# Moving the modulation tiles of the second layer, in a two-layer encoder

### What does this kernel compute?

```python
for l in range(DEPTH):                       # DEPTH = 2, SEQ = 256, D_MODEL = 1024, float32
    mod = silu(c) @ ada_w[l] + ada_b[l]
    sh1, sc1, g1, sh2, sc2, g2 = split(mod, 6)
    h = rmsnorm(x, norm_mix_g[l]) * (1.0 + sc1) + sh1
    if l % 2 == 0:
        mixed = concat(hgrn2(h @ even_w_in), neighbourhood_attention(...)) @ even_w_out
    else:
        z = h @ odd_w_in                     # 1024 x 5120
        mixed = concat(dilated_attention(z[..., :n_c]), multiscale_pool(z[..., n_c:])) @ odd_w_out
    x = x + g1 * mixed
    h = rmsnorm(x, norm_ffn_g[l]) * (1.0 + sc2) + sh2
    x = x + g2 * conv_ffn(h, ffn_w_up[l], ..., ffn_w_down[l])
return rmsnorm(x, final_norm_g)
```

### What was edited?

Three things change. In the odd projection VectorE splits the next unit first and takes the tiles afterwards. Tiles 24 to 31 move from the second up projection to the second down projection: SyncE's queue fetches them, one behind each of the loads 1 to 8, and VectorE adds each behind a split; the second up projection becomes a loop. In the dilated attention ScalarE takes the exponential ahead of the copy of the turned probabilities, VectorE scales step s - 4 ahead of shifting step s (it scaled s - 3 after shifting s), and the output turns come a step later on TensorE and ScalarE.

```diff
-LAST_TILES = tuple(range(4, 20, 2))
+LAST_TILES = (0, 1, 1, 1, 1, 1, 1, 1, 1, 0, 0)
 # SyncE
             def late_tile(j):
-                k, q = j // 3, j % 3
+                k, q = (j // 3, j % 3) if j < 24 else (j - 24, 3)
                 sp.wait_ge(ada_used, ADA3 + j - 1)
                 sp.dma_start(ada_raw[:, j % 2, :], ada_w[1, ...]).then_inc(late_landed[j % 2], 16)
...
             up(1, UP1)
-            down(1, DN1)
+            j = 24
+            for u in range(N_DN):
+                load(0, DN1 + u, ffn_w_down[1].rearrange("(u k p) n -> u p k n", p=P, k=2)[u])
+                for _ in range(LAST_TILES[u]):
+                    late_tile(j)
+                    j += 1
 # GpSimd
-            for j in range(24, 32):
-                pool.wait_ge(ada_used, ADA3 + j - 1)
-                k = j - 24
-                pool.dma_start(ada_raw[:, j % 2, :], ada_w[1, k * P:(k + 1) * P, 5120:6144]).then_inc(last_landed[j % 2], 16)
 # VectorE, second layer's FFN
-                    for u in range(N_UP):
-                        up_step(False)(0, first_up + u)
-                        if u in LAST_TILES:
-                            late_tile(24 + LAST_TILES.index(u))
-                stream(dve, first_down, N_DN if l == 0 else N_DN - SPLIT, 4, lambda i, n: split_lo(i, n + SPLIT))
+                    stream(dve, first_up, N_UP, 4, up_step(False))
...
+                    j = 24
+                    for u in range(N_DN):
+                        if u < N_DN - SPLIT:
+                            split_lo(0, first_down + u + SPLIT)
+                        for _ in range(LAST_TILES[u]):
+                            late_tile(j)
+                            j += 1
 # VectorE, odd projection
             for p in range(N_OI):
                 for s in BESIDE.get(p, ()):
                     dilated(s)
+                split_lo(0, OI + p + SPLIT)
                 for _ in range(LATE_TILES[p]):
                     late_tile(j)
                     j += 1
-                split_lo(0, OI + p + SPLIT)
 # dilated attention, VectorE: the block that scales now stands ahead of the one that shifts
-                base, r = STEPS, s - 3
+                base, r = STEPS, s - 4
 # dilated attention, ScalarE: the exponential now stands ahead of the copy
-                if s >= 5 and s % 2:
-                    j = (s - 5) // 2
+                if s >= 7 and (s - 6) % 2:
+                    j = (s - 6) // 2
 # dilated attention, TensorE
-                if s >= 5 and s % 2:
-                    j = (s - 5) // 2
+                if s >= 6 and s % 2 == 0:
+                    j = (s - 6) // 2
...
-            dilated(STEPS + 2)
-            dilated(STEPS + 3)
+            for s in range(STEPS + 2, STEPS + 6):
+                dilated(s)
```

More of the change, by code:

```diff
@@ L254, in encoder @@
         late_landed = [sem(f"late_landed{i}") for i in range(2)]
-        last_landed = [sem(f"last_landed{i}") for i in range(2)]
         ada_used, acc_zeroed, mod_summed, mod_ready = sem("ada_used"), sem("acc_zeroed"), sem("mod_summed"), sem("mod_ready")
@@ L659, in dilated @@
             def dilated(s):
-                base, r = STEPS, s - 2
+                base = STEPS
+                if s < STEPS:
+                    act.wait_ge(shifted, base + s + 1)
+                    nc.scalar.activation(cs[s % 4], cs[s % 4], ACT.Exp, bias=stat[:, s % 4, 1:2],
+                                         accum_out=stat[:, s % 4, 2:3]).then_inc(exp_done, 1)
+                r = s - 2
                 if 0 <= r < STEPS:
@@ L713, in _ @@
             nc.scalar.activation(h_hi[:, 4:8, :], work[:, 4:8, :], ACT.Copy).then_inc(h_hi_ready, 1)
-            for s in range(BESIDE_ENDS, STEPS + 4):
+            for s in range(BESIDE_ENDS, STEPS + 7):
                 dilated(s)
@@ L717, in _ @@
                     preload(ACT.Sqrt)
-                if s in (12, STEPS + 3):
-                    half = 0 if s == 12 else 1
+                if s in (14, STEPS + 6):
+                    half = 0 if s == 14 else 1
                     act.wait_ge(out_placed, STEPS // 2 + 4 * (half + 1))
@@ L985, in out_projection @@
                         split_lo(0, n + SPLIT)
[L987 to L1001, removed]
             def ffn(l, first_up, first_down, idx):
@@ L1038, in ffn @@
                 else:
-                    for u in range(N_UP):
-                        up_step(False)(0, first_up + u)
-                        if u in LAST_TILES:
-                            late_tile(24 + LAST_TILES.index(u))
-                stream(dve, first_down, N_DN if l == 0 else N_DN - SPLIT, 4, lambda i, n: split_lo(i, n + SPLIT))
-                if l == 1:
+                    stream(dve, first_up, N_UP, 4, up_step(False))
+                if l == 0:
+                    stream(dve, first_down, N_DN, 4, lambda i, n: split_lo(i, n + SPLIT))
+                else:
+                    j = 24
[5 more added lines that the diff above has]
+                            j += 1
                     keep_mods(4, 8, aux[:, 1])
@@ L1064, in _, with late_tile @@
                                                       a.rearrange("p (b r) -> p b r", r=RES)))
-            def dilated(s):
-                base, r = STEPS, s - 3
[L1068 to L1073, removed]
+            def late_tile(j):
+                k, q = (j // 3, j % 3) if j < 24 else (j - 24, 3)
+                dve.wait_ge(ada_used, ADA3 + j - (0 if j > 24 else 1))
+                dve.wait_ge(late_landed[j % 2], 16 * (j // 2 + 1))
+                sums = mod_acc[:, q * 1024:(q + 1) * 1024]
+                if k == 0:
+                    ins = dve.tensor_scalar(sums, ada_raw[:, j % 2, :], cact[:, 0:1], None, ALU.mult)
+                else:
+                    ins = dve.scalar_tensor_tensor(out=sums, in0=ada_raw[:, j % 2, :], scalar=cact[:, k:k + 1], in1=sums,
+                                                   op0=ALU.mult, op1=ALU.add)
+                ins.then_inc(ada_used, 1)
+            def dilated(s):
+                base, r = STEPS, s - 4
                 if 0 <= r < STEPS:
@@ L1082, in dilated @@
                                       stat[:, r % 4, 3:4], None, ALU.mult).then_inc(out_taken, 1)
+                if s < STEPS:
+                    dve.wait_ge(scored, base + s + 1)
+                    if s >= 4:
+                        dve.wait_ge(turned, base + s - 3)
+                    link(dil_shift(s))
+                    dve.tensor_reduce(stat[:, s % 4, 1:2], cs[s % 4], AX_X, ALU.max, negate=True).then_inc(shifted, 1)
             dve.wait_ge(s_odd, 32)
@@ L1091, in _ @@
                     j += 1
-                split_lo(0, OI + p + SPLIT)
             mixed_lo(MIX_AT[1] + 1, slice(4, 8))
-            for s in range(BESIDE_ENDS, STEPS + 3):
+            for s in range(BESIDE_ENDS, STEPS + 4):
                 dilated(s)
```

### What did one profiled run look like?

The page is one execution under the profiler, slowest core; times in us unless marked ns, Lnnn a source line. Parts: engine busy times, 40 slices in busy tenths (PEclk is TensorE's granted clock), DMA queues, the critical chain, the costliest instruction groups (busy, mean ns, idle before and its releaser), DMA issues.

```text
span 896.0 us, 16790 instructions
## 1 busy us (share of the span) xinstructions
PE 796.3 (89%) x6581; PEld 753.6 (84%) x6581; DVE 594.7 (66%) x856; ACT 424.0 (47%) x665; POOL 66.2 (7%) x72
## 2 busy tenths in 40 slices
PE   3499998977889999999976667999899899999996
PEld 3399995666879999999976667999778899999995
DVE  3966777788668999754473334876535878887444
ACT  4344474314246666653343222544534666666332
POOL 0200117000200000000000000620000000000000
PEclk9799996596989999999988888999899999999998
DMA  9999894303438998655614455665505378865501
GB/s 363 340 275 322 276 305 153 106 24 124 141 95 246 290 286 264 204 212 199 223 51 162 163 170 178 230 225 203 171 1 141 107 218 245 244 217 189 195 39 48
DMA packets 160052, 171.24 MB, mean 191 GB/s; under 512 B 5178, under 2 KB 142339, under 8 KB 158979
## 3 DMA queue, kind: packets, MB, share of 16 engines
q1 hardware_dynamic: 153667, 147.50, 51.8%
q0 software_dynamic: 6336, 23.07, 7.2%
HBM read 169.50 MB, written 1.05 MB: 190 GB/s over the span
## 4 chain that ended last, share of the span: by engine, by line
PE 73%; DVE 15%; DMA 8%; issue 2%; ACT 1%; SPq 1%; DVEq 0%; POOLq 0%; ACTq 0%
PE acc L1119 46%; PE big L1119 13%; DMA ada_raw<-in_ada_w 7%; DVE w_lo L752 4%; DVE mod_acc L821 2%; DVE qk L306 2%; PE big L1278 2%; PE aux L1179 1%; PE acc L1283 1%; DVE mod_acc L999 1%; PE big L1393 1%; PE aux L1255 1%; DVE mod_acc L762 1%; DVE work L795 1%; DVE rstd L783 1%
## 5 line engine op out<-in xcount | busy, mean ns | idle before, releaser
L1119 PE MATMUL acc<-h_hi,w_hi 128*128 128x256 f32 x1248 | 358.6, 287 | 36.2 <-DVE w_lo L752 17.5
L1119 PE MATMUL acc<-h_lo,w_hi 128*128 128x256 f32 x1248 | 354.3, 284 | 0.0
L1119 PE MATMUL acc<-h_hi,w_lo 128*128 128x256 f32 x1248 | 354.1, 284 | 0.0
L752 DVE TENSOR_TENSOR w_lo<-w_raw,w_hi 128x1024 fp32r<-128x1024 f32 x220 | 266.3, 1235 | 106.4 <-ACT w_hi L498 106.3
L1119 PEld LDWEIGHTS acc<-h_hi,w_hi 128*128 128x128 f32 x1248 | 244.0, 195 | 39.5 <-issue 19.8
L498 ACT ACTIVATE w_hi<-w_raw 128x1024 fp32r<-128x1024 f32 x220 | 224.5, 1050 | 94.2 <-PE big L1119 62.4
L1119 PEld LDWEIGHTS acc<-h_lo,w_hi 128*128 128x128 f32 x1248 | 244.0, 195 | 0.3
L1119 PEld LDWEIGHTS acc<-h_hi,w_lo 128*128 128x128 f32 x1248 | 243.6, 195 | 0.0
L1119 PE MATMUL big<-hid_hi,w_hi 128*128 (+1 forms) x352 | 97.5, 277 | 0.0
L1119 PE MATMUL big<-hid_lo,w_hi 128*128 (+1 forms) x352 | 97.2, 276 | 0.0
L1119 PE MATMUL big<-hid_hi,w_lo 128*128 (+1 forms) x352 | 97.2, 276 | 0.0
(11 more groups left out here) (191 smaller groups left out, 887.5 us busy)
## 6 DMA issues: line engine op xcount, KB each, us to landing
w_raw<-in_ffn_w_up SPq DMA_DIRECT2D x88, 512.0 KB, 5.0
ada_raw<-in_ada_w POOLq DMA_DIRECT2D x44, 512.0 KB, 5.9
w_raw<-in_ffn_w_down SPq DMA_DIRECT2D x44, 512.0 KB, 4.0
w_raw<-in_odd_w_in SPq DMA_DIRECT2D x40, 512.0 KB, 4.6
ada_raw<-in_ada_w SPq DMA_DIRECT2D x36, 512.0 KB, 5.7
w_raw<-in_even_w_in SPq DMA_DIRECT2D x32, 512.0 KB, 6.3
ada_first<-in_ada_w SPq DMA_DIRECT2D x5, 1024.0 KB, 8.0
w_raw<-in_even_w_out SPq DMA_DIRECT2D x8, 512.0 KB, 5.7
```

What stands on the lines that cost most here:

```text
L752: dve.tensor_tensor(w_lo[:, n % SPLIT, part], w_raw[:, n % RAW, part], w_hi[:, n % SPLIT, part].bitcast(F32), ALU.subtract).then_inc(s_lo, 1)
L1119: ins = pe.matmul(dst, lhsT, rhs, start=start and n == 0, stop=stop and n == 2, skip_group_check=True)
```

### How fast was the old version?

| | before |
|---|---|
| median of 3 runs | 897.63 us (895.3 to 906.74) |
| profiled execution, its time and its span | 897.63 us, 896.0 us |
| mean granted TensorE clock | 0.925 of full speed |
| TensorE busy | 796.3 us, 89% |
| VectorE busy | 594.7 us, 66% |
| ScalarE busy | 424.0 us, 47% |
| GpSimd busy | 66.2 us, 7% |
| one half of a unit rounded on ScalarE (mean) | 1050 ns |
| one half of a unit split on VectorE (mean) | 1235 ns |
| one tile added on VectorE (mean, L999) | 1326 ns |

### What was expected?

Two stretches were to decide: waits on tile transfers in the odd projection and SyncE's queue in the second down projection. 897.6 - 39 (odd projection) - 1 (attention) + 30 (down projection) = 888 us, range 873 to 903.

### Did it help?

The edit cost 3.7% of the run time.

The changed kernel takes 933.08 us (927.31 to 936.39, 4 runs) against 897.68 us: 1.037 times the time of before, 95% interval 1.028 to 1.046. Its profiled execution, a fifth one (938.17 us), spans 936.5 us.

The account below looks back on a forecast made before the run.

Parts of the forecast that it names:

- The odd projection's first units: Odd projection, units 1 to 8: with the split first, 11.6 us per unit falls to 6.4 to 7; 39 us gained.
- The deeper attention pipeline: Dilated attention: the new order on VectorE, ScalarE and TensorE gains 1 us at most.
- The second down projection: Tiles 26 to 31 ahead of weight loads 4 to 9 in SyncE's queue: six rounds cost 25 us, 30 us lost altogether.
- The forecast round: Second down projection: split, tile, transfer and split form one round of about 10 us where PE needs 5.5.
- The sum behind the last tile: End of the second down projection: the last modulation sum, now behind tile 31, adds about 5 us.
- The slower end that the prediction named: Odd projection transfer-bound at 9 us per unit, saving only 21 us; down rounds 12 us: about 917 us; slower 0.07.

### Why was the prediction wrong?

The forecast was 888 us, a little faster; the changed kernel took 933 us, 3.7% slower. The main cause is two closed rounds that the change made, chains of waits in which each engine waits for the next and the last for the first: one through VectorE in the dilated attention, +31.0 us, and one through SyncE's queue in the second down projection, +38.4 us. Together they are nearly twice the gain of 37.4 us in the odd projection. Had the attention gained its 1 us, this gain and the loss in the down projection would have left about the time of before; the 31 us decide. Of the two losses 46.0 us are idle time of TensorE; the other 23.4 us are the same matmuls taking longer, at a granted clock of 0.86 to 0.91 where it had been 0.96 to 1.00.

- **The odd projection's first units, forecast 39 us gained: right in mechanism, and in size partly by luck.** The tile's addition stood ahead of the split that frees the next load, so each unit paid a whole tile transfer. The stretch up to the first attention scores went from 94.2 to 56.8 us, and with nothing but the split moved ahead of the tiles the kernel took 868.5 us, 3.1% less than before. The 39 us were eight units going from 11.6 to between 6.4 and 7 us. But the stretch that was read, 465 to 557 us, holds nine units (434 matmuls in the trace, 48 to a unit), so 10.3 us each, and they went to 5.4 to 6.9 us. The old pace was read too slow and the new one forecast too slow, and the two errors offset each other.
- **"The deeper attention pipeline gives 1 us at most": the step that failed.** It cost 31.0 us (18.3 up to the pooling, 12.7 behind it). The change is called deeper, but only the producer was moved: VectorE scales step s - 4 at its step s, where it used to be done with it one step earlier, while TensorE still asks for the scaling of step s - 4 before its value product in step s. The slack of one step was used up. VectorE comes to the scaling behind a tile and a split that wait for the end of TensorE's previous unit, so unit, rounding, split, tile and scaling stood in one round of 9.6 us or more, where a unit with its attention step took 7.8 us. TensorE's wait for the scaled output rose from 0.3 to 20.3 us. With the scaling alone put back at its old place 25.3 of the 31.0 us returned (911.0 us in all); what holds the other 5.7 us stays open. The prediction gave no working for this term: it did not compare, step by step, when VectorE now delivers and when TensorE asks.
- **The two parts of the change met.** The attention's new order by itself cost 14.6 us and the earlier split by itself next to nothing; together they cost 31. Moving the tile behind the split, which brought the gain, also put the tile's 1.2 us between the split and the scaling: the round was 8.4 us with the new order alone and 9.6 us or more with both. Pricing each part against the kernel before could not show that.
- **The second down projection, forecast 30 us lost: right in mechanism, too small in size; it lost 38.4.** Each weight load stood in SyncE's queue behind a tile's transfer, and that behind a wait for an earlier tile's addition. With the same tiles fetched through GpSimd's queue the stage went from 100.9 to 69.9 us, so the queue's order alone was 31 us. The forecast round was about 10 us and measured 11.3, because it counted one half of the split: the load's two halves were waited for together, so behind the first rounding of 1.06 us both halves of the split, 0.98 and 1.22 us, lay in the round. The sum behind the last tile, forecast at 5 us, kept 7.5 us with the tiles on GpSimd's queue: 4.7 us of waiting, and 2.7 us because the sum and the unit behind it ran at a lower clock.
- **The second up projection, for which the forecast had no term, took 126.0 us for 121.6.** That is not the change: with the same loop it took 121.5 us where the tiles came by GpSimd's queue and 122.3 us where the scaling was put back.
- **The slower end that the prediction named**, about 917 us, had the odd projection bound by transfers at 9 us per unit and down rounds of 12 us. The first units ran at 5.4 to 6.9 us and the rounds took 11.3; it was from the tenth unit on, and by a wait on VectorE, that units took 9.6 us or more.

The Trainium skill, page "DMA: Bandwidth & Descriptors", section "Issuing engines are not separate DMA queues", says that transfers started by different engines run on the same 16 DMA engines, and that starting them on several engines saves only the time it takes to start them. The measurement here differs, and it decides: fetching the tiles from GpSimd gave back 31 us in this stage. SyncE's waits for the tiles' additions, 70.8 us of them, no longer stood ahead of the weight loads, and a load landed 4.0 us after its issue instead of 5.4.

### What carries over to other kernels?

When a stage of a pipeline is moved a step later on one engine, list for the consumer which step it asks for and when; a pipeline is deeper only if the consumer's wait moves too, and otherwise the slack is spent. A transfer that waits for the consumer of an earlier one must not stand ahead of loads that do not need that wait: SyncE worked its list in order here, and the tiles' waits cost 5 to 6 us in each of six units. Price the parts of a change together, along the order in which each engine meets them, since a part that is free by itself may lengthen a round that another part closes.

### What did the runs show of the hardware that was not expected?

Splits and tile additions on VectorE took up to 2.4 times their time while GpSimd ran its pooling sums. The timeline of VectorE in the changed kernel, around the middle of GpSimd's work (which runs from 535.1 to 553.7 us):

```profile
530.72 1.28 DVE L1064 SCALAR_TENSOR_TENSOR mod_acc<-ada_raw,cact,mod_acc 128x1024 f32<-128x1024 f32 x1
...
539.03 3.01 DVE L1064 SCALAR_TENSOR_TENSOR mod_acc<-ada_raw,cact,mod_acc 128x1024 f32<-128x1024 f32 x1
```

The same addition took 1.28 us before and 3.01 us beside GpSimd. The Trainium skill, page "SBUF — State Buffer", section "SBUF: two separate sides", says that VectorE operations with two inputs in SBUF and GpSimd operations that read SBUF share a pair of ports, which one of them holds for its whole instruction; this addition has two such inputs, and the number fits that: the GpSimd sum under way when it began ended at 541.0 us, and the addition at 542.0 us.

TensorE's granted clock fell where it had to wait in each unit: 1.00 in the down projection before, 0.86 after, and the 16 matmuls of the last modulation sum, which had 1.84 us before, took 3.25 us right behind the 8.0 us wait. After a wait of 5.0 us in the attention, matmuls started 213 ns apart for 4.6 us, at a granted clock of 0.50 (the lower of the two levels, 1.2 GHz), and then 115 ns apart at 1.00 (2.4 GHz). A round of waits so costs more than the waits, here about half as much again: 23.4 us on top of 46.0.

In some stretches matmuls of this shape started 118 ns apart rather than 113 at a granted clock of 1.00: in the second up projection of the changed kernel, and in the odd projection of the kernel with the scaling put back, whose up projection ran at 113. The cause stays open.
